# A depthwise conv on TensorE in 32x32 corners: 16 channels and 2 frame phases in each, with transfers back to channel order issued by ScalarE

**Trace summary.** How to read it: one execution, slowest core, us unless ns; L and a number is a source line. 1 busy time by engine, 2 the same in 40 slices (tenths; PEclk the granted TensorE clock), 3 DMA queues, 4 the chain that set the end, 5 groups by cost and what they waited for, 6 DMA issues and landing times.

```text
span 2192.2 us, 42497 instructions; the slowest of 8 cores (2176.0 to 2192.2 us)
## 1 busy us (share of the span) xinstructions
PE 2094.8 (96%) x14052; PEld 963.8 (44%) x14052; DVE 1513.9 (69%) x2371; ACT 1016.6 (46%) x1871; POOL 912.3 (42%) x1271
## 2 busy tenths in 40 slices
PE   6599999999889999999999999999999999999994
PEld 2244444444434444444444444444444444444442
DVE  2476666786667666778676677666667866666775
ACT  2354445554445444455444555444455544445552
POOL 1234444553533454445344344344334434433443
PEclk9899999999999999999999999999999999999996
DMA  9866455455636655655888434453544445344242
GB/s 161 168 157 149 107 138 136 125 129 141 128 81 155 157 109 128 137 129 144 185 171 186 122 109 126 119 136 90 125 122 110 124 120 133 93 126 120 93 110 64
DMA packets 209447, 283.07 MB, mean 129 GB/s; under 512 B 94224, under 2 KB 162192, under 8 KB 205392
## 3 DMA queue, kind: packets, MB, share of 16 engines
q1 hardware_dynamic: 191920, 229.24, 39.5%
q0 software_dynamic: 17312, 51.12, 14.1%
HBM read 140.20 MB, written 85.54 MB: 103 GB/s over the span
## 4 chain that ended last, share of the span: by engine, by line
PE 89%; SPq 3%; DMA 2%; DVE 2%; issue 1%; POOL 1%; ACT 1%; DVEq 0%; POOLq 0%; ACTq 0%
PE pb L339 48%; PE pb L430 19%; PE pb L372 10%; PE pb L351 10%; SPq L1021 2%; PE pb L414 1%; DMA w_gb<-wb 1%; SPq L1011 1%; DMA Sb<-a2T 1%; PE pb L381 1%; DVE xres L669 0%; DVE yT L663 0%; DVE cT L783 0%; DVE csq L758 0%; ACT vn L559 0%
## 5 line engine op out<-in xcount | busy, mean ns | idle before, releaser
L430 PE MATMUL pb<-w_o,yT 128*128 128x512 bf16 (+1 forms) x2080 | 461.7, 383 | 14.2 <-DVE yT L663 14.2
L683 DVE SCALAR_TENSOR_TENSOR xres<-xres,pb 128x512 f32<-128x512 f32 (+1 forms) x260 | 173.2, 684 | 350.3 <-PE pb L430 350.3
L492 ACT ACTIVATE nt_a<-xres 128x512 bf16<-128x512 f32 (+1 forms) x260 | 162.7, 626 | 359.4 <-DVE xres L683 358.9
L430 PEld LDWEIGHTS pb<-w_o,yT 128*128 128x128 bf16 (+1 forms) x2080 | 205.5, 99 | 264.4 <-issue 24.1
L914 POOL TENSOR_TENSOR tT<-tT,tmpa 128x512 f32<-128x512 f32 x128 | 181.8, 1448 | 328.4 <-ACT tmpa L575 328.4
L879 POOL TENSOR_TENSOR psc<-pst 128x2 f32<-128x2 f32 (+1 forms) x130 | 84.2, 648 | 532.0 <-ACT nt_a L492 531.8
L372 PE MATMUL pb<-Sb,Wst 128*32 128x512 bf16 (+1 forms) x4352 | 235.6, 375 | 20.4 <-DMA Sb<-a2T 20.4
L339 PE MATMUL pb<-xT,w_bg 128*128 128x512 bf16 (+1 forms) x1088 | 232.6, 372 | 18.3 <-DMA w_bg<-wb 18.2
L339 PE MATMUL pb<-xT,w_bv 128*128 128x512 bf16 (+1 forms) x1088 | 232.3, 372 | 15.1 <-DVE csq L793 13.5
L513 ACT ACTIVATE sgb<-pb 128x512 f32<-128x512 f32 x128 | 76.4, 597 | 363.4 <-PE pb L339 363.4
L339 PE MATMUL pb<-xT,w_ga 128*128 128x512 bf16 (+1 forms) x1088 | 228.7, 368 | 6.4 <-ACT vn L553 3.3
(11 more groups left out here) (102 smaller groups left out, 2565.3 us busy)
## 6 DMA issues: line engine op xcount, KB each, us to landing
Sb<-a2T SPq DMA_DIRECT2D x512, 135.0 KB, 3.7
xres<-xp SPq DMA_DIRECT2D x64, 512.0 KB, 7.5
x1f<-xres SPq DMA_DIRECT2D x64, 512.0 KB, 2.9
xres<-x1f SPq DMA_DIRECT2D x64, 512.0 KB, 6.0
yp<-xres SPq DMA_DIRECT2D x64, 512.0 KB, 3.1
x1b<-xres POOLq DMA_DIRECT2D x64, 256.0 KB, 4.7
xT<-xpT POOLq DMA_DIRECT2D x15, 1024.0 KB, 9.8
w_o<-wb POOLq DMA_DIRECT2D x4, 1024.0 KB, 24.1
```

The costliest lines, as they stand in the source:

```text
L430: ins = e.matmul(bank(key)[:un.pt, :], lhsT=yT[:, k, 128 * j:128 * j + un.pt], rhs=W["o0" if n2 == 0 else "o1"][:, k, :], start=(k == 0), ...
L492: e.activation(out=junk[:PT, n2, :], in_=xres[j][:PT, 512 * n2:512 * n2 + 512], func=AF.Square, accum_out=pst[:PT, j, 1, n2:n2 + 1]).then_ ...
L683: e.scalar_tensor_tensor(out=xres[j][:PT, 512 * n2:512 * n2 + 512], in0=xres[j][:PT, 512 * n2:512 * n2 + 512], scalar=ALPHA, in1=bank(key) ...
```

**Starting point.**

| what | value |
|---|---|
| time, median of 3 (lowest to highest) | 2193.27 us (2192.72 to 2194.25) |
| the profiled execution's own time | 2193.77 us |
| its span on the slowest core | 2192.2 us |
| spans of the 8 cores | 2176.0 to 2192.2 us |
| mean granted TensorE clock of the cores | 0.981 to 0.985 |
| PE busy | 2094.8 us (96%), 14052 matmuls |
| PE weight loads busy | 963.8 us (44%) |
| VectorE busy | 1513.9 us (69%) |
| ScalarE busy | 1016.6 us (46%) |
| GpSimd busy | 912.3 us (42%) |
| conv matmuls L372 in the chain that ended last | 10% of the span |
| bytes moved by DMA | 283.07 MB, 129 GB/s |
| transfers Sb<-a2T | 512, 135.0 KB each, 3.7 us from issue to landing |

**Task.**

```python
def layer(x, conv_hist, w_in, a_ln_g, a_ln_b, a_ws, a_bias, b_conv_w, b_conv_b,
          b_ln_g, b_ln_b, w_out, post_ln_g, post_ln_b):
    h = jnp.einsum('bsd,de->bse', x, w_in)
    u, v, ga, bv, bg, gb = jnp.split(
        h, [W_A, 2 * W_A, 3 * W_A, 3 * W_A + W_B, 3 * W_A + 2 * W_B], axis=-1)
    u = jax.nn.gelu(u, approximate=False)
    v = layer_norm(jax.nn.gelu(v, approximate=False), a_ln_g, a_ln_b)
    y_a = u * spatial_gating(v, a_ws, a_bias) * jax.nn.silu(ga)
    a = bv * jax.nn.sigmoid(bg)
    c, new_hist = depthwise_causal_conv(conv_hist, a, b_conv_w, b_conv_b)   # 31 taps
    y_b = jax.nn.silu(layer_norm(c, b_ln_g, b_ln_b)) * jax.nn.silu(gb)
    y = jnp.einsum('bse,ed->bsd', jnp.concatenate([y_a, y_b], axis=-1), w_out)
    x_new = layer_norm(ALPHA * x + y, post_ln_g, post_ln_b)
    return x_new, new_hist, v
```

**Change tried.** The conv's operand no longer holds four shifts. a2T keeps even and odd frames apart, and Sb has, in each group of 32 partitions, 16 channels x 2 frame phases. A weight tile is 32x32: it takes both phases of the input of 16 channels to both phases of the output. Sixteen such tiles (4 row groups x 4 column groups of the array) are addressed one after the other. A full unit has 2 halves x 16 tap pairs x 16 tiles = 512 matmuls of 256 columns, where it had 128 of 512; the four banks of the conv are all complete at its end. Sixteen transfers into Sb remain, each of 16 partitions x 4 x 271 bf16, in place of 32 partitions x 4 x 540. The result comes out with the phases on partitions and in another order of channels. The layer norm runs in that layout: the two halves of a bank have their own bias, scale and shift, so that ScalarE's evictions and silus become two of 256 columns each, and mean and reciprocal root have 256 columns per unit. Behind the silus of blocks 0 and 1, and again behind those of 2 and 3, ScalarE issues eight transfers (sixteen per unit, each 16 partitions x 4 x 256 float32) from cT to the new buffer cU, where each partition is again one channel. VectorE's product with the gate reads cU, waits for all sixteen transfers, writes the frames back in order, and moves in every unit to a place behind the gating of the next unit. The host permutes the columns of w_gb and the rows of w_out to fit, and prepares taps and vectors; a parity matrix takes the place of the matrix of ones in the statistics.

```diff
@@ -245,17 +248,18 @@
         tmpa = [sb(f"tmpa{i}", [128, TT]) for i in range(4)]
         tTt = sb("tT", [128, 4, TT])
         vn = sb("vn", [128, 4, WA], BF16)
-        a2T = sb("a2T", [128, 4, 544], BF16)
-        Sb = sb("Sb", [128, 16, 540], BF16)
+        a2T = sb("a2T", [128, 8, 272], BF16)
+        Sb = sb("Sb", [128, 8, 272], BF16)
         sgb = sb("sgb", [128, 4, TT])
-        cT = sb("cT", [128, 4, TT])
+        cT = sb("cT", [128, 4 * TT])
         csq = sb("csq", [128, 4, TT])
+        cU = sb("cU", [128, 4, TT])
         mean_sb = sb("mean_sb", [128, TT])
...
@@ -307,10 +317,17 @@
         banks = [es.enter_context(nc.psum_tensor(f"pb{i}", [128, 512], F32)) for i in range(NBANK)]
         bank = lambda key: banks[pb.buf(key)]
 
-        def views(un):
-            if un.sample:
-                return a2T[:, :, 0:128].rearrange("p m (s c) -> p m s c", c=64), Sb
-            return a2T[:, :, :].unsqueeze(2), Sb
+        def a2seg(un):
+            return a2T[:, :, 0:64].rearrange("p g (s c) -> p g s c", c=32) if un.sample else a2T[:, :, 0:271].unsqueeze(2)
+
+        def cb(un, r):
+            return cT[:, r * un.T:(r + 1) * un.T]
+
+        def halves(ap):
+            return ap.rearrange("p (h t) -> p h t", h=2)
+
+        def by_phase(ap):
+            return ap.rearrange("p (q o) -> p o q", o=2)
...
@@ -353,32 +370,40 @@
                 ins.then_inc(s_grp, 1)
 
         def pe_conv(e, un):
-            a2v, Sv = views(un)
-            if un.n % LU == 0:
+            n, TH = un.n, un.T // 2
+            if n % LU == 0:
                 e.wait_ge(s_wst, un.layer + 1)
-            e.wait_ge(s_sb, SB[un.n + 1])
-            for m in range(4):
-                key = (un.n, "conv", m)
-                pe_free(e, key)
-                for mm in range(8):
-                    for g in range(4):
-                        out = bank(key)[32 * g:32 * g + 32, 0:un.T]
-                        if un.sample:
-                            out = out.rearrange("p (s c) -> p s c", c=DEC_SEQ)
-                            rhs = Sv[:, 4 * m + g, 4 * mm:4 * mm + 64 * len(un.segs)].rearrange(
-                                "p (s c) -> p s c", c=64)[:, :, 0:DEC_SEQ]
-                        else:
-                            rhs = Sv[:, 4 * m + g, 4 * mm:4 * mm + un.T]
-                        ins = e.matmul(out, lhsT=Wst[:, 4 * m + g, mm, :], rhs=rhs, start=(mm == 0), stop=(mm == 7),
-                                       tile_position=(0, 32 * g))
-                ins.then_inc(s_grp, 1)
+            for r in range(4):
+                pe_free(e, (n, "conv", r))
+            for h in range(2):
+                e.wait_ge(s_sb[h], SB[n + 1])
+                for i in range(16):
+                    for r in range(4):
+                        rows = slice(32 * r, 32 * r + 32)
+                        for j in range(4):
+                            out = bank((n, "conv", r))[32 * j:32 * j + 32, h * TH:h * TH + TH]
+                            if un.sample:
+                                out = out.rearrange("p (s c) -> p s c", c=16)
+                                rhs = Sb[rows, 4 * h + j, i:i + 64].rearrange("p (s c) -> p s c", c=32)[:, :, 0:16]
+                            else:
+                                rhs = Sb[rows, 4 * h + j, i:i + TH]
+                            ins = e.matmul(out, lhsT=Wst[rows, 4 * h + j, i, :], rhs=rhs, start=(i == 0), stop=(i == 15),
+                                           tile_position=(32 * r, 32 * j))
+                        if h == 1 and i == 15:
+                            ins.then_inc(s_grp, 1)
 
         def pe_stats(e, un):
+            TH = un.T // 2
+            if un.n == 0:
+                e.wait_ge(s_ones, 16)
             for b, kind in enumerate(["mean", "sq"]):
                 key = (un.n, kind, 0)
                 pe_free(e, key)
                 e.wait_ge(s_cadd, 6 * un.n + 5 + b)
-                e.matmul(bank(key)[:, 0:un.T], lhsT=onesb[:], rhs=csum[:, b, 0:un.T], start=True, stop=True).then_inc(s_grp, 1)
+                for h in range(2):
+                    ins = e.matmul(bank(key)[:, 0:TH], lhsT=onesb[:], rhs=csum[:, b, h * TH:h * TH + TH], start=(h == 0),
+                                   stop=(h == 1))
+                ins.then_inc(s_grp, 1)
 
         def pe_bias(e):
...
@@ -475,11 +500,23 @@
 
 
         def act_cs(e, un):
-            n, l, T = un.n, un.layer, un.T
-            for m in range(4):
-                e.wait_ge(s_cn, 8 * n + 2 * m + 2)
-                e.activation(out=cT[:, m, 0:T], in_=cT[:, m, 0:T], func=AF.Silu, scale=bgc(l, m),
-                             bias=bbc(l, m)).then_inc(s_cs, 1)
+            n, l, T, TH = un.n, un.layer, un.T, un.T // 2
+            for r in range(4):
+                e.wait_ge(s_cn, 8 * n + 2 * r + 2)
+                for h in range(2):
+                    c = cb(un, r)[:, h * TH:h * TH + TH]
+                    ins = e.activation(out=c, in_=c, func=AF.Silu, scale=cvc(l, 1, r, h), bias=cvc(l, 2, r, h))
+                ins.then_inc(s_cs, 1)
+                if r == 1 and n:
+                    e.wait_ge(s_yb, 4 * n)
+                if r % 2:
+                    e.wait_ge(s_cs, 4 * n + r + 1)
+                    for j in range(4):
+                        for o in range(2):
+                            b0, p0 = 16 * (2 * j + r // 2), 32 * j + 16 * o
+                            e.dma_start(out=cU[b0:b0 + 16, :, o * TH:o * TH + TH],
+                                        in_=cT[p0:p0 + 16, (r - 1) * T:(r + 1) * T].rearrange("p (g t) -> p g t", g=4)
+                                        ).then_inc(s_un, 16)
 
         def act_out(e, un):
             n, PT = un.n, un.pt
...
@@ -505,35 +542,38 @@
 
         def act_gb(e, un):
             n, T = un.n, un.T
-            if n and not un.sample:
-                e.wait_ge(s_yb, 4 * n)
+            prev = n - 2 if n and units[n - 1].sample else n - 1
             for m in range(4):
                 key = (n, "gb", m)
                 e.wait_ge(s_grp, pb.full(key))
+                if n and not un.sample:
+                    e.wait_ge(s_yb, 4 * prev + m + 1)
                 e.activation(out=b_gb(un, m), in_=bank(key)[:, 0:T], func=AF.Silu).then_inc(s_ev["A"], 1)
 
         def act_conv(e, un):
-            n, l, T = un.n, un.layer, un.T
+            n, l, TH = un.n, un.layer, un.T // 2
             if n:
                 e.wait_ge(s_ya, 4 * n)
-                e.wait_ge(s_yb, 4 * n)
+                e.wait_ge(s_un, 256 * n)
             else:
                 e.wait_ge(s_vec, 16)
-            for m in range(4):
-                key = (n, "conv", m)
+            for r in range(4):
+                key = (n, "conv", r)
                 e.wait_ge(s_grp, pb.full(key))
-                e.activation(out=cT[:, m, 0:T], in_=bank(key)[:, 0:T], func=AF.Identity, bias=cbc(l, m), scale=1.0)
-                e.activation(out=csq[:, m, 0:T], in_=bank(key)[:, 0:T], func=AF.Square, bias=cbc(l, m),
-                             scale=1.0).then_inc(s_ev["A"], 1)
+                for h in range(2):
+                    t = slice(h * TH, h * TH + TH)
+                    e.activation(out=cb(un, r)[:, t], in_=bank(key)[:, t], func=AF.Identity, bias=cvc(l, 0, r, h), scale=1.0)
+                    ins = e.activation(out=csq[:, r, t], in_=bank(key)[:, t], func=AF.Square, bias=cvc(l, 0, r, h), scale=1.0)
+                ins.then_inc(s_ev["A"], 1)
 
         def act_mean(e, un):
-            n, T = un.n, un.T
+            n, TH = un.n, un.T // 2
             key = (n, "mean", 0)
             e.wait_ge(s_grp, pb.full(key))
             if n:
                 e.wait_ge(s_sq, 2 * J[n])
-            e.copy(out=mean_sb[:, 0:T], in_=bank(key)[:, 0:T])
-            e.activation(out=nt_a[:, 0:T], in_=bank(key)[:, 0:T], func=AF.Square).then_inc(s_ev["A"], 1)
+            e.copy(out=mean_sb[:, 0:TH], in_=bank(key)[:, 0:TH])
+            e.activation(out=nt_a[:, 0:TH], in_=bank(key)[:, 0:TH], func=AF.Square).then_inc(s_ev["A"], 1)
 
         def act_v(e, un):
             n, PT = un.n, un.pt
...
@@ -658,9 +697,10 @@
 
         def dve_yb(e, un):
             n, T = un.n, un.T
+            e.wait_ge(s_un, 256 * (n + 1))
             for m in range(4):
-                e.wait_ge(s_cs, 4 * n + m + 1)
-                e.tensor_tensor(out=yT[:, 4 + m, 0:T], in0=cT[:, m, 0:T], in1=b_gb(un, m), op=ALU.mult).then_inc(s_yb, 1)
+                e.tensor_tensor(out=by_phase(yT[:, 4 + m, 0:T]), in0=halves(cU[:, m, 0:T]), in1=by_phase(b_gb(un, m)),
+                                op=ALU.mult).then_inc(s_yb, 1)
 
         def dve_norm(e, un, j):
             n, PT = un.n, un.pt
...
@@ -701,7 +741,7 @@
 
         def dve_bv(e, un):
             n, segs = un.n, un.segs
-            a2v, Sv = views(un)
+            seg = a2seg(un)
             e.wait_ge(s_hist, n + 1)
             if un.last and CV[n]:
                 e.wait_ge(s_ocs, 16 * CV[n])
@@ -710,8 +750,10 @@
```

(136 more changed lines are left out.)

2 lines of the change are left out of this document (1 added, 1 removed).

**Estimate beforehand.** TensorE was taken to set the pace. 2193 us less 80 (conv) and 15 (copies), plus 20 (stalls) and 30 (sample units and end), gave 2148; pairs nearer the column bound made 2143 us likeliest, range 2090 to 2225.

**Outcome.** Run time went up by 27.8%.

| | before | after |
|---|---|---|
| median time | 2193.44 us | 2803.06 us |
| ratio of the two | | 1.2781 (95% interval 1.2751 to 1.2811) |
| span of the profiled core, cores | 2192.2 us, 2176.0 to 2192.2 | 2820.8 us, 2758.5 to 2820.8 |
| mean granted TensorE clock, cores | 0.981 to 0.985 | 0.865 to 0.887 |
| PE busy, matmuls | 2094.8 us (96%), 14052 | 2266.3 us (80%), 27176 |

What follows compares the result with a forecast made beforehand.

Steps and rivals of the forecast that it cites:

- The price of a matmul pair: Conv of a full unit: 512 matmuls at 8.6 ns each with weight load, 4.4 us; 2.5 us saved, 80 us in 32 units.
- ScalarE's queue: Sixteen transfers before the next gate tanh: 10 us of issues, 0.6 us of stall in 32 units, 20 us lost.
- The wait for the copies into Sb: TensorE before the conv: copies shrink to a quarter of their bytes; 15 of 20.4 us waited come back.
- The last wait: Closing matmuls after the last silu: path grows by about 11 us; with the sample units' exposed 10 us, together 30 us.
- Sixteen tiles at once: Conv of a full unit: sixteen matmuls at once instead of four, by columns half the work, 3.5 us.
- The strongest path to slower: ScalarE's issues take 15 us or more; gate, bank and product 4 us late in 32 units, +128 us; slower had 0.25.

**Why the prediction was wrong.**

The forecast was 2143 us, in a range of 2090 to 2225, and 50 us faster; measured were 2803.06 against 2193.44 us, 610 us slower. The main cause is the largest of three: TensorE ran out of instructions in the conv, which took 13.1 us where it had taken 7.0 and the forecast had 4.4.

1. **The price of a matmul pair: the step that failed most.** The forecast took 8.6 ns for a matmul with its weight load from a conv of 128 small pairs, multiplied by 512 and had 4.4 us for a conv that took 7.0 us. It took 13.1 us. (Up to the next block that conv of 128 took 1.26 us and not 1.1, 9.8 ns a pair; 512 would still be only 5.0 us.) 128 pairs are just what one fetch of 16.4 KB brings, and no conv of the changed kernel paused for more than 1 us before its 152nd pair, so that row could not show what comes after. With 512 pairs in a row TensorE stands still again and again, in later bursts after each 128, for 1.5 to 5.0 us; all 96 such pauses end 1.0 to 1.6 us after an instruction packet has landed. Splitting the old kernel's conv into 512 pairs, with no corner in it, cost 244 us; halving the pairs in the new one gave 248 us back (one run each). The trace agrees with the Trainium skill, Runtime: NRT & Kernel Launch, section Instruction fetch mechanics, on fetches in blocks of 16 KiB, 256 instructions. It does not agree that the fetch is hidden behind the issue of instructions: it showed for 227.7 us. The count of packets beside the count of instructions was in the page before.

2. **ScalarE's queue: right place, wrong size.** The forecast saw that sixteen issues stand ahead of the tanh that frees TensorE's banks, put them at 10 us and the stall at 0.6 us in a unit. The issues took 10.2 us, but the silus in two parts took 4.2 instead of 2.94 us, and from the first silu to the tanh it was 14.8 us where the forecast had 12.9; w_gb waited 2.7 us. With the issue moved to SyncE and nothing else the kernel took 2612.81 us, 190 us less.

3. **A write that was not priced.** VectorE's gating write goes to even and odd frames in turn, 544 bytes apart, and took 2.6 us in place of 0.69. Four of them begin only when ScalarE's tanh comes, so VectorE's product and with it TensorE's output product came late: 3.7 us in a unit. With the same write in phase order, all even frames first, it takes 0.685 us, and the kernel 2662.87 us. It costs this only because ScalarE is late: with the issue on SyncE, the faster write brings no more than some 13 us (2600 us), as the slow writes then run while TensorE is still at w_bv and w_gb. The order is the cause; why that order is slow, no run shows. The Trainium skill, SBUF — State Buffer, section Door 1: The DMA port swizzle, says that each access that crosses to another 16-byte line pays; the trace is in line with it, 5.1 ns for an element against 1.3, but no run varied the distance.

4. **The detour through cU.** The forecast gave its landing no time of its own in a full unit. With the issue moved and the write fast, 162 us are left over the 2438 us of the old kernel with 512 pairs. The output product still waited 144.0 us in that run, against 14.2 us in the kernel before, all in the first layer, around the sample units and at the change of layer. About 46 us of it lie in the full units of the first layer away from those: where a load of 1 MB or more was under way, the last of the sixteen transfers landed 7.3 to 11.0 us after its issue, and in the other full units 1.8 to 3.3 us. No run took the loads away.

5. **The clock.** Behind the pauses of the unit read in detail, TensorE's granted clock was 0.57 to 0.62 for 3 to 4 us. v, w_gb and the output product ran 1.2 to 1.7 us longer each, and no term of the forecast had this.

6. **What held.** The wait for the copies into Sb fell from 20.4 to 0.2 us. The last wait grew from 10.14 to 21.50 us, the 11 us forecast. Sixteen tiles at once do halve the work in columns: with 256 pairs of 512 columns, the issue on SyncE and the fast write, the conv took 3.7 us in place of 7.0 where no pause fell into it. But mostly one did, and a full unit of the second layer took 63.4 us in place of 63.9. That run, with half of the channels' own weights left out, still took 2343.08 us.

The strongest path to slower had ScalarE's issues stretch to 15 us and gave 2250 us. Its chain of gate, bank and product is what happened, by 8 us in a unit and not by 4; the issues themselves did not stretch.

By runs, 244 us go with the count of pairs (old kernel, split), 203 us with the late ScalarE and the scattered writes behind it (2803 to 2600), and 162 us are left. That they make up the 610 us is no check, as the last is the difference of the other two runs. A check is the halving of the pairs: it gave 248 us in the changed kernel and 257 us in the one with the issue on SyncE and the fast write (2600 to 2343).

**What to carry to other kernels.**

Price a matmul by its instructions as well as its columns, and take the price from a run of them longer than one fetch: a burst of 128 pairs says nothing of the 300th. Count what stands in a queue ahead of the operation that frees a buffer, in issues and in silus. When a layout changes, look at the innermost stride of every write into it, also of those that only changed their order.

**What the runs showed of the hardware that I had not expected.**

Behind the first burst of a long conv TensorE got about 128 pairs of weight load and matmul in each 3.5 to 5.0 us in the stretches shown, with 32, 128 and 256 columns alike. When the count was halved the fetch did not vanish: mostly one pause stayed in the conv, and where none did, one of 1.45 us stood in v behind it.
